# RWKV layers: the iclr's linear pieces right behind the key norm, normed keys in another slot, two products moved from GpSimd to VectorE

### What is the reference?

```python
r, k, v = jnp.einsum('sbtd,sde->sbte', jnp.stack([xr, xk, xv]), P['rwkv_w_rkv'][j])
a = jax.nn.sigmoid(P['rwkv_a0'][j] + (xa @ P['rwkv_a1'][j]) @ P['rwkv_a2'][j])
if v_first is None:
    v_first = v
else:
    gate_v = jax.nn.sigmoid(P['rwkv_v0'][j - 1] + (xv @ P['rwkv_v1'][j - 1]) @ P['rwkv_v2'][j - 1])
    v = v + (v_first - v) * gate_v
kk = _l2norm(hd(k * P['rwkv_k_k'][j]))
k = k * (1 + (a - 1) * P['rwkv_k_a'][j])
decay = jnp.exp(-jnp.exp(w_log))
o, S = _rwkv7_scan(hd(r), hd(decay), hd(k), hd(v), kk, hd(a), S0)
```

### What does the change do?

ScalarE makes the linear pieces of `a` before, not after, it takes out the second pair of value tiles. VectorE forms the normed keys first, writes them into H (whose normed input is dead by then) and so frees the raw keys' slot S[4] after the next product; `v_first` is read back into S[4] instead of H. The two products with the inverse decay move from GpSimd to VectorE, ahead of the two small copies. In layer 3 the product of the normed keys with the exclusive decay is written to S[4] and now waits for the blend of the values. The split of slab 8 moves between the second and third scan.

```diff
                 project(S[3], 4, 0)
                 head_rstd(S[7], 1.0, 0)
-                project(S[3], 4, 1)
                 act.wait_ge(sem("mix_split"), after(act, "mix_split", 3 * KC))
                 for c in range(KC):
                     ins = fn(S[2][:, c, :], S[1][:, c, :], ACT.Identity, bias=omka[:, j, c:c + 1], scale=pcol("k_a", j, c))
                 ins.then_inc(signal("a_lin"), 1)
+                project(S[3], 4, 1)
                 if j:
                     act.wait_ge(sem("v_first_kept"), 16)
-                    act.wait_ge(sem("shift_saved"), after(act, "shift_saved", 2))
-                    act.dma_start(H, A["v_first"].rearrange("(c p) t -> p c t", p=P)).then_inc(sem("v_first_back"), 16)
+                    act.wait_ge(sem("keys_made"), after(act, "keys_made", 2) + 1)
+                    act.dma_start(S[4], A["v_first"].rearrange("(c p) t -> p c t", p=P)).then_inc(sem("v_first_back"), 16)
...
                 K, B, Vv, R = S[2], S[1], S[3], S[5]
+                dve.wait_ge(sem("shift_saved"), after(dve, "shift_saved"))
+                dve.wait_ge(sem("rk_ready"), after(dve, "rk_ready"))
+                for c in range(KC):
+                    ins = stt(H[:, c, :], S[4][:, c, :], pcol("k_k", j, c), S[7][:, c, :])
+                ins.then_inc(signal("vector_chain"), 1)
                 dve.wait_ge(sem("a_lin"), after(dve, "a_lin"))
                 tt(K, S[4], K).then_inc(signal("keys_made"), 1)
                 split_lo(slabs[7])
-                dve.wait_ge(sem("rk_ready"), after(dve, "rk_ready"))
-                dve.wait_ge(sem("keys_made"), told["keys_made"])
-                for c in range(KC):
-                    ins = stt(S[4][:, c, :], S[4][:, c, :], pcol("k_k", j, c), S[7][:, c, :])
-                ins.then_inc(signal("vector_chain"), 1)
-                split_lo(slabs[8])
                 dve.wait_ge(sem("vector_chain"), told["vector_chain"])
-                stt(B, B, -1.0, S[4]).then_inc(signal("keys_made"), 1)
+                stt(B, B, -1.0, H).then_inc(signal("keys_made"), 1)
...
-                for c in range(4):
-                    V.tensor_tensor_scan(S[7][:, c, :], seg64[:, :], S[6][:, c, :], 0.0, ALU.mult, ALU.add)
-                split_lo(slabs[9])
-                for c in range(4, KC):
+                for c in range(KC):
+                    if c == 2:
+                        split_lo(slabs[8])
                     ins = V.tensor_tensor_scan(S[7][:, c, :], seg64[:, :], S[6][:, c, :], 0.0, ALU.mult, ALU.add)
                 ins.then_inc(signal("vector_chain"), 1)
+                split_lo(slabs[9])
                 dve.wait_ge(sem("vector_chain"), told["vector_chain"])
                 tt(S[6], S[7], S[6], ALU.subtract).then_inc(signal("ge_ready"), 1)
                 split_lo(slabs[10])
                 dve.wait_ge(sem("e_excl"), after(dve, "e_excl"))
-                tt(S[4], S[4], S[6]).then_inc(signal("a_done"), 1)
+                if j:
+                    dve.wait_ge(sem("v_mixed"), after(dve, "v_mixed"))
+                tt(S[4], H, S[6]).then_inc(signal("a_done"), 1)
                 split_lo(slabs[11])
+                dve.wait_ge(sem("keys_made"), told["keys_made"])
+                dve.wait_ge(sem("e_neg"), after(dve, "e_neg"))
+                tt(K, K, S[6]).then_inc(signal("keys_scaled"), 1)
+                tt(B, B, S[6]).then_inc(signal("keys_scaled"), 1)
                 dve.wait_ge(sem("e_incl"), after(dve, "e_incl"))
                 V.tensor_copy(dec64, S[7][:, :, CH - 1:NPR:CH])
                 V.tensor_copy(els[:, :, :], seqs(S[7])[:, :, :, NT - 1])
-                dve.wait_ge(sem("shift_saved"), after(dve, "shift_saved"))
...
-            def scaled_keys(j):
-                if j:
-                    pool.wait_ge(sem("v_first_back"), 16)
-                    pool.wait_ge(drained["scalar"], mark[("v2", j, KC - 1), 0] + 1)
-                    G.tensor_tensor(H, H, S[3], ALU.subtract).then_inc(signal("gpsimd_chain"), 1)
-                    pool.wait_ge(sem("gpsimd_chain"), told["gpsimd_chain"])
-                    G.tensor_tensor(H, H, S[0], ALU.mult).then_inc(signal("gpsimd_chain"), 1)
-                    pool.wait_ge(sem("gpsimd_chain"), told["gpsimd_chain"])
-                    G.tensor_tensor(S[3], S[3], H, ALU.add).then_inc(signal("gpsimd_chain"), 1)
-                    pool.wait_ge(sem("gpsimd_chain"), told["gpsimd_chain"])
-                pool.wait_ge(sem("e_neg"), after(pool, "e_neg"))
-                pool.wait_ge(sem("keys_made"), after(pool, "keys_made", 2))
-                G.tensor_tensor(S[2], S[2], S[6], ALU.mult).then_inc(signal("keys_scaled"), 1)
-                G.tensor_tensor(S[1], S[1], S[6], ALU.mult).then_inc(signal("keys_scaled"), 1)
+            def mixed_values(j):
+                pool.wait_ge(sem("v_first_back"), 16)
+                pool.wait_ge(drained["scalar"], mark[("v2", j, KC - 1), 0] + 1)
+                G.tensor_tensor(S[4], S[4], S[3], ALU.subtract).then_inc(signal("gpsimd_chain"), 1)
+                pool.wait_ge(sem("gpsimd_chain"), told["gpsimd_chain"])
+                G.tensor_tensor(S[4], S[4], S[0], ALU.mult).then_inc(signal("gpsimd_chain"), 1)
+                pool.wait_ge(sem("gpsimd_chain"), told["gpsimd_chain"])
+                G.tensor_tensor(S[3], S[3], S[4], ALU.add).then_inc(signal("v_mixed"), 1)
```

More of the change, by code:

```diff
@@ L3510, in rwkv @@
                         sample_free()
-                    elif c == 2:
-                        scaled_keys(j)
+                    elif c == 2 and j:
+                        mixed_values(j)
                     if c >= 2:
```

### Where does the old version spend its time?

The page is one execution under the profiler, slowest core; times in us unless marked ns, Lnnn a source line. Parts: engine busy times, 40 slices in busy tenths (PEclk is TensorE's granted clock), DMA queues, the critical chain, the costliest instruction groups (busy, mean ns, idle before and its releaser), DMA issues.

```text
span 2316.3 us, 54804 instructions
## 1 busy us (share of the span) xinstructions
PE 2045.1 (88%) x23495; PEld 1890.1 (82%) x23495; DVE 1485.1 (64%) x2217; ACT 972.4 (42%) x1659; POOL 575.7 (25%) x938
## 2 busy tenths in 40 slices
PE   4989986999999787899989697999988899779997
PEld 3878866999878776799989676999867788569997
DVE  4685445897367456499555665897376754458963
ACT  3641133555356403455435324555345311435543
POOL 8010000463024211145201550354000500004530
PEclk9989998999989888999999899999989899989999
DMA  3430122455424323255434253354424101224542
GB/s 99 150 104 22 32 68 73 131 166 171 130 85 134 90 82 89 91 165 164 157 123 155 83 162 109 127 165 155 135 87 148 46 22 32 68 73 156 166 157 78
DMA packets 272112, 257.77 MB, mean 111 GB/s; under 512 B 30708, under 2 KB 267222, under 8 KB 271870
## 3 DMA queue, kind: packets, MB, share of 16 engines
q1 hardware_dynamic: 221472, 219.49, 29.7%
q10 hardware_dynamic: 45870, 20.44, 3.3%
q0 software_dynamic: 4528, 14.33, 2.3%
HBM read 235.69 MB, written 18.54 MB: 110 GB/s over the span
## 4 chain that ended last, share of the span: by engine, by line
PE 51%; DVE 7%; ACT 3%; issue 2%; POOL 0%; ACTq 0%; DMA 0%; DVEq 0%; POOLq 0%
PE wide L533 6%; PE bank L533 6%; PE wide L534 6%; PE wide L535 6%; PE bank L534 6%; PE bank L535 6%; DVE arena L2442 3%; PE wide L544 2%; ACT arena L1700 1%; DVE arena L2439 1%; PE wide L756 1%; PE wide L741 1%; PE wide L753 1%; ACT w_hi L1700 1%; PE wide L484 1%
## 5 line engine op out<-in xcount | busy, mean ns | idle before, releaser
L2442 DVE TENSOR_TENSOR w_lo<-ring,w_hi 128x2048 fp32r<-128x2048 f32 (+1 forms) x208 | 472.5, 2274 | 292.0 <-ACT w_hi L1700 289.5
L533 PE MATMUL wide<-arena_rounded,w_hi 128*128 128x288 f32 x1632 | 495.9, 304 | 60.8 <-DVE arena_rounded L2442 47.7
L533 PE MATMUL bank<-arena_rounded,w_hi 128*128 128x288 f32 x1632 | 494.6, 303 | 25.0 <-issue 25.0
L534 PE MATMUL bank<-arena_rounded,w_hi 128*128 128x288 f32 x1632 | 489.2, 300 | 0.0
L534 PE MATMUL wide<-arena_rounded,w_hi 128*128 128x288 f32 x1632 | 488.8, 299 | 0.0
L535 PE MATMUL bank<-arena_rounded,w_lo 128*128 128x288 f32 x1632 | 487.9, 299 | 0.0
L535 PE MATMUL wide<-arena_rounded,w_lo 128*128 128x288 f32 x1632 | 487.3, 299 | 0.0
L1700 ACT ACTIVATE w_hi<-ring 128x2048 fp32r<-128x2048 f32 (+1 forms) x208 | 391.3, 1883 | 138.0 <-PE bank L535 71.4
L533 PEld LDWEIGHTS wide<-arena_rounded,w_hi 128*128 128x128 f32 x1632 | 313.6, 192 | 71.9 <-issue 67.1
L533 PEld LDWEIGHTS bank<-arena_rounded,w_hi 128*128 128x128 f32 x1632 | 314.3, 193 | 26.9 <-issue 26.0
L534 PEld LDWEIGHTS bank<-arena_rounded,w_hi 128*128 128x128 f32 x1632 | 314.3, 193 | 0.6
(11 more groups left out here) (483 smaller groups left out, 2713.1 us busy)
## 6 DMA issues: line engine op xcount, KB each, us to landing
ring<-in_ffn_w_up SPq DMA_DIRECT2D x88, 1024.0 KB, 5.1
ring<-in_ffn_w_down SPq DMA_DIRECT2D x32, 896.0 KB, 4.7
ring<-in_rwkv_w_rkv SPq DMA_DIRECT2D x24, 1024.0 KB, 5.2
ring<-in_ffn_w_down SPq DMA_DIRECT2D x16, 1024.0 KB, 5.2
ring<-in_gdn_w_in SPq DMA_DIRECT2D x16, 1024.0 KB, 5.8
ring<-in_hgrn_w_in SPq DMA_DIRECT2D x16, 1024.0 KB, 5.4
ring<-in_rwkv_w_o SPq DMA_DIRECT2D x8, 1024.0 KB, 5.8
sraw<-in_state_rwkv_wkv POOLq DMA_DIRECT2D x32, 128.0 KB, 3.0
```

The costliest lines, as they stand in the source:

```text
L533: nc.tensor.matmul(out, wh, xh, start=first, stop=False)
L534: nc.tensor.matmul(out, wh, xl, start=False, stop=False)
L2442: return V.tensor_tensor(out, a, b, op)
```

### How long did it take before?

| | |
|---|---|
| median of 3 runs (lowest, highest) | 2329.25 us (2320.0, 2330.2) |
| time of the profiled execution | 2318.11 us |
| its span | 2316.3 us |
| TensorE / VectorE / ScalarE / GpSimd busy | 88% / 64% / 42% / 25% |
| layer 0: key norm's last exponential | 105.8 to 107.9 us |
| layer 0: last bonus product of VectorE ends | 167.1 us |
| layer 3: key norm's last exponential | 1762.4 to 1764.5 us |
| layer 3: sigmoids of the value gate | 1791.8 to 1796.0 us |
| layer 3: GpSimd's blend of the values | 1796.2 to 1815.5 us |
| layer 3: last bonus product of VectorE ends | 1837.8 us |

### What did the forecast say?

TensorE's slabs were taken to bound the stage until one waits for its low part, and VectorE to end last before the inverse. 11.5 us in layer 0 and 11 in layer 3 gave about 23 off 2329.25: 2306 us, range 2295 to 2317.

### Did it help?

Run time went down by 1.1%.

The changed kernel took 2305.93 us in the median of 4 runs (2302.25 to 2312.02) against 2329.72 us of the kernel before on the same chip: a ratio of 0.9892, 95% interval 0.9862 to 0.9921, 23.8 us faster. A second timing of it, on another occasion, gave 2300.34 us against 2331.58 (0.988, 0.9846 to 0.9914).

The account below looks back on a forecast made before the run.

Parts of the forecast that it names:

- A gap and a slow stretch of 7.5 us a layer: Layer 0, and likewise layer 3: TensorE's 5.11 us wait for slab 7's low part and half-speed matmuls after it go, some 7.5 us.
- ScalarE's rounding of slab 7: Layer 0: it slips to about 115.0 us, its low part is there at 117.3, when TensorE needs it, at 118.0.
- The two products would cost VectorE 2.56 us each: Ahead of the bonus products: VectorE makes them at 2.56 us each, instead of GpSimd at 5.13 a product.
- About 3 us would be won on top of the gap: Layer 0, ahead of the bonus products: copies of 3.36 and 5.18 us fall under 1 together, products add 2.56 each.
- the prediction's listing of ends: Layer 0: split of slab 11 ended 142.4, products 147.4, copies 148, bonus pairs 155.4 instead of 167.1; 11.5 us in all.
- The copies were slow: Layer 0: copies of 32 and 64 elements took 3.36 and 5.18 us while GpSimd multiplied; alone under 1 us for both.
- In layer 3 the sum was 11 us: Layer 3: sigmoids about 7 us earlier, blend ends near 1808, bonus pairs end about 1827 instead of 1837.8 us.
- a small wait of TensorE for slab 11: Layer 3: a small wait of TensorE for this slab stays; no size given.
- The way to slower: Both layers: GpSimd's blend slows VectorE, TensorE waits for several low parts; some 8 us lost, 2337 us; chance of slower 0.03.
- The total, 23 us: Whole kernel: about 23 us off 2329.25, so 2306 us; chance of faster by over 0.5% 0.86.

### Why was the prediction right?

The main cause: TensorE no longer waits for the low part of the last values' slab. In the kernel before, ScalarE took two value tiles out of PSUM, the second of which TensorE had yet to finish, and rounded a slab (1.92 us) before it made the linear pieces of `a`. VectorE stood 13.7 us in layer 0 and 15.1 in layer 3 for these pieces ahead of its splits, and so TensorE stood 5.1 us for a split in both. With only that order undone in the changed kernel, timed side by side with it, the kernel took 2316.38 us against 2300.34: 16.0 of the gain of 31 us that the changed kernel showed in that timing (23.8 in the first). Earlier timings of the same two kernels, each beside the kernel before but not beside each other, had put them only 1.6 us apart, so the 16.0 rests on the side-by-side timing and on the traces. The second cause is the move of two products off GpSimd: with them put back, the stretches from the key norm to the bonus products took 5.0 us more in each layer. The shares add up: 15 us for the order, 10 for the products, out of 25.0 us in both stretches together. Just behind the stretches the products brought some 2.4 us more, since TensorE no longer waits 5.24 us for a bonus product and then works at a lower clock: the piece from the stretch's end to VectorE's first product with a mask took 7.50 us in layer 0 of the kernel before at a granted clock of 0.64, 6.25 us at 1.00 in the changed one, and 7.90 us with the products put back.

Step by step, as the prediction put it:

- A gap and a slow stretch of 7.5 us a layer would go. Right: undoing the order cost 7.5 and 7.3 us in the traces. It is more than the 5.1 us of the wait because of the clock. In the kernel before, TensorE's granted clock was 0.63 between 120 and 125 us and 0.69 between 125 and 130, so part of that time was at 1.2 GHz, and back at 1.00 (2.4 GHz) from 130 to 135. It finished 8 matmuls in the 1.93 us that it was busy up to 125, where at the full clock it does 15, and 29 from 125 to 130, where the next five microseconds have 40: at 0.125 us a matmul some 2.3 us, which with the wait makes 7.4; the changed kernel has 1.00 in the whole stretch of 48.66 us. The Trainium skill, "TensorE: Matmul & The Clock Gate", section "What's actually happening", describes the same two speeds, with the lower one following idleness; the trace agrees.
- ScalarE's rounding of slab 7, the last one of the values, would slip, and the low part would come just in time, 11.5 us after the exponential began (117.3 less 105.8). Measured 11.4, and TensorE had no wait.
- The two products would cost VectorE 2.56 us each, and the copies under 1 us together. Measured 5.02 us for both products and 0.40 for both copies.
- About 3 us would be won on top of the gap in each layer. This is the term that was mis-sized: the products on VectorE alone took 5.2 and 4.9 us out of the stretches, and 1.6 and 1.1 us more just behind them. The prediction set two stretched copies, 8.5 us, against two products of 2.56 and the copies. But VectorE's wait of 1.7 us ahead of the copies belongs to the same bill: from the end of the last split (149.5) to the first receptance product (159.6) the kernel before needed 10.1 us, the changed one needs 5.1 (148.3 to 153.4). The two terms add up to 10.5 us; the prediction's listing of ends had counted the wait rightly and gives 11.7 (167.1 less 155.4), and 11.5 went into the sum, near the measured 12.6. Of the rest 0.7 us is VectorE's new order, which brought 1.4 in layer 3.
- The copies were slow "exactly while GpSimd multiplied". Right as to the coincidence, but the copies cost nothing: with them moved behind GpSimd's products they took 0.19 and 0.21 us and the kernel took 2331.6 us against 2330.1. What was paid for was GpSimd's 10.4 us against VectorE's 5.0.
- In layer 3 the sum was 11 us, with the blend starting about 7 us earlier, ending about 45.6 us after the key norm's exponential began (1808 less 1762.4), and a small wait of TensorE for slab 11, the last one of the receptance. Measured 12.4 us, 6.0 us (27.8 us after that exponential began, not 33.8), 45.5 us and 2.0 us.
- The way to slower, VectorE's scans and splits slowed by the blend so that TensorE waits for several low parts in turn, didn't come about in the changed kernel: while the blend ran, VectorE had one split to make and was not slowed by it (2.29 us); the third step of the blend waited instead, 7.20 us against 5.13. That was a close thing. In one of two traces of the changed kernel with only ScalarE's order undone the blend's third step began first; VectorE's split took 7.12 us and TensorE stood 3.3 us for it, in place of the 2.0 us for slab 11. It cost little: the stretch was 0.3 us longer than in the other trace (70.63 against 70.35).
- The total, 23 us, against 23.8 measured. So close a match is in part luck: the stretches alone gained 25.0 us, and a second timing showed 31.2.

GpSimd's product took 5.13 us for 128 x 2304 elements, VectorE's 2.56, a factor of 2.0. The Trainium skill, "GPSIMD Engine Reference", section "3.1 Elementwise — side-by-side cycle accounting", has 1.96 for an addition of the same kind; the trace agrees.

One thing stays open. With the products on VectorE alone the kernel took 2311.05 us, 19 us below before (the interval ends at 13), while its trace shows 10.1 us in the two stretches and 2.7 just behind them, and no other changed code. With ScalarE's order undone in the changed kernel, which leaves the products and the normed keys' slot, it was 20.9 and 15.2 us below before in two timings, and the traces show 12.6 and 12.2. The side-by-side timing settled the order's share; whether the products bring more than the 12 to 13 us that the traces show, no run here settles.

### What carries over to other kernels?

Where one engine's stream mixes results that another engine waits for with evacuations that themselves wait, put what is ready first: here four microseconds of ready work stood behind a tile that TensorE had yet to finish, and the price was paid two engines on, by the engine that sets the time. A wait that stops TensorE can cost more than its length, by what runs at the lower clock after it: here 5.1 us became 7.4. And a small operation that looks slow may only be waiting inside its own bar: before taking it for a cost, see what it would have had to wait for anyway.

### What did the runs show of the hardware?

A VectorE instruction that meets a running GpSimd product doesn't run slower beside it; it stands until that instruction ends and then takes its usual time, and the reverse holds too. With ScalarE's order alone changed, three such hand-overs in a row came out within 0.15 us of that rule, and a receptance product of 0.45 us lasted 5.39. Which of the two waits is a matter of who starts first: in the changed kernel VectorE's split began 0.14 us ahead of GpSimd and took 2.29 us, and GpSimd's step 7.20. In the second trace of the kernel with ScalarE's order undone it was the other way round; VectorE's split and GpSimd's step:

```profile
1814.17 7.12 DVE L2442 TENSOR_TENSOR w_lo<-ring,w_hi 128x2048 fp32r<-128x2048 f32 x1 [11.53 <-ACT w_hi L1700]
...
1813.99 5.16 POOL L3534 TENSOR_TENSOR arena<-arena 128x2304 f32<-128x2304 f32 x1
```

The Trainium skill, "SBUF — State Buffer", section "Who interferes with whom", puts it as "Issue order, not op shape, decides who blocks", for VectorE operations with two SBUF inputs and for copies in a two-port mode. The traces agree for products with two inputs and for these copies; in which mode the copies ran they don't show.

The other finding is how far code that is the same differs from one execution to the next. The span less the two stretches from the key norm to the bonus products was 2179.3 us in the quickest of the nine traces and 2194.1 in the slowest. Much of it lies ahead of anything that was changed. Take one group of four matmuls that TensorE makes ahead of the slabs of the first layer's keys. Its row in the timeline of the changed kernel:

```profile
62.91 2.12 PE L484 MATMUL bank<-tm,ring 64*128 64x288 f32 x4
```

and the row of the same group in the first trace with ScalarE's order undone:

```profile
59.80 1.23 PE L484 MATMUL bank<-tm,ring 64*128 64x288 f32 x4
```

TensorE is busy from 60 to 65 us in both. In the changed kernel's trace it has a granted clock of 0.50 there, the lower level of 1.2 GHz, and finishes 12 matmuls; in the other it has 1.00 and finishes 22, some of them already of the next group. The key norm's last exponential then starts at 112.2 us in the first and at 105.0 in the second. The first trace of before had the quick start as well (1.00 here, key norm at 105.8). The 6.4 us between that and 112.2 are the larger part of the 10.0 us by which these two traces differ outside the stretches, and so of why they differ by 15 us in span where the medians differ by 23.8. Why the clock comes up early in some executions and late in others, no run here shows. A gain of this size is read from the stretch where it arises, and then confirmed by kernels timed side by side.
